# State-space outputs: two groups taken together, full-array products first, then half-array products in turn on two banks

## The diff under test

In `y_phase` groups are taken in pairs (g2 = 0 and 1). For each pair both full-array products are issued first, then the real and imaginary half-array products of the two groups in turn, so that neighbours use different rows and different banks. The waits for both banks move ahead of the first product of a round of four pairs. The strand yields after two pairs instead of after every product, and the plans of four engines (TensorE, ScalarE, VectorE, SyncE; one place in GpSimd's) are written anew for it. The plan's first and later lines also place dense and norm pieces elsewhere. Cut to its core (most plan lines left out):

```diff
 PLAN = {
     "pe": """
...
-d74 s16 d3 s8 d s8 d20
-s16 d3 s8 d s8 d20 s24 d4 s24 d15 s16 d3 s8 d s8 d9 s24 d4 s24 d14 s16 d3 s8 d s8 d10 s24 d2 s3 d s21 d32 s48 d26 p
+d80 s16 d3 s8 d s8 d19 s16
+d3 s8 d s8 d12 s2 d5 s2 d17 s16 d4 s8 d s8 d9 s2 d5 s2 d13 s16 d4 s8 d2 s8 d10 s2 d3 s2 d35 s4 d20 p
...
             def y_phase(p, blk):
+
                 w.wait_ge(l_tt, ("tt", p, blk))
                 w.wait_ge(l_tc, ("tc", p, blk))
                 w.wait_ge(sm_act, ("xb", p, blk))
                 w.wait_ge(vs, ("carry" if p else "xc0", p, blk))
                 for q in range(2):
+                    bank = lambda g2: 7 - g2 - 2 * (blk == 3 and q)
+                    for g2 in range(2):
+                        if blk == 0 and q == 0:
+                            w.wait_ge(an, ("ln", 4 + p, 0, bank(g2) - 6))
+                        elif blk == 3 and q:
+                            w.wait_ge(sm_act, ("xc", p, 3, 7, 1))
+                        else:
+                            w.wait_ge(sm_act, ("yo", p, blk, 0, g2) if q else ("yo", p, blk - 1, 1, g2))
                     for i in range(4):
                         for g2 in range(2):
                             gl = (q * 4 + i) * 2 + g2
-                            bank = 7 - g2 - 2 * (blk == 3 and q)
-                            if i == 0:
-                                if blk == 0 and q == 0:
-                                    w.wait_ge(an, ("ln", 4, 0, bank - 6) if p == 0 else ("ln", 5, 0, bank - 6))
-                                elif blk == 3 and q:
-                                    w.wait_ge(sm_act, ("xc", p, 3, 7, 1))
-                                else:
-                                    w.wait_ge(sm_act, ("yo", p, blk, 0, g2) if q else ("yo", p, blk - 1, 1, g2))
-                            o = PS(bank, i * 128, [[1, 128]])
-                            e.matmul(o, hbuf(4, p).b(o_T + gl * 256, [[1, 128]]), u8(blk, gl), start=True, stop=False)
-                            yield
-                            for im in range(2):
-                                c = gl // 2 * 512 + im * 256
-                                x = e.matmul(o, hbuf(4, p).b(o_C + c, [[1, 128]], g2 * 64, 64), X.b(o_xb + c, [[1, 128]], g2 * 64, 64), start=False, stop=(im == 1))
+                            e.matmul(PS(bank(g2), i * 128, [[1, 128]]), hbuf(4, p).b(o_T + gl * 256, [[1, 128]]), u8(blk, gl), start=True, stop=False)
+                        for im in range(2):
+                            for g2 in range(2):
+                                c = (q * 4 + i) * 512 + im * 256
+                                x = e.matmul(PS(bank(g2), i * 128, [[1, 128]]), hbuf(4, p).b(o_C + c, [[1, 128]], g2 * 64, 64), X.b(o_xb + c, [[1, 128]], g2 * 64, 64), start=False, stop=(im == 1))
                                 if im and i == 3:
                                     x.then_inc(*small_mm(("yp", p, blk, q, g2)))
-                                yield
+                        if i % 2:
+                            yield
```

More of the change, by code:

```diff
@@ L88 @@
     "pe": """
[L89 to L96, removed]
@@ L97 @@
-n d p n d n d n d n d p n d n d n d4 p n d3 n d p d2 p d3 n d p n d2 n d n d p d17 p d2 p d5 p2 d3 p d p d12 n2 d3 n d n d n d2 n d2 n d n d n d n7
-d15 s16 d3 s16 d17 s16 d3 s16 d26 s24 d4 s3 d4 s21 d17 s16 d3 s8 d s8 d9 s24 d4 s24 d15 s16 d3 s8 d s8 d9 s24 d4 s24 d32 s48 d80 p d2 p d2 p d4 p d6 n
-d n d4 n d n d3 n2 d3 n d n d4 n d n d2 n d n d3 n d n d4 n2 d37 p d2 p d6 p d3 p d216 p d9 p d43 p d4 p d43 p2
+d n8 d8 n2 d n2 d n2 d n2 d8 n d n d n d n d n d5 n2 d3 n d52 s8 d6 s16 d5 s8 d6 s16 d5 s8 d7 s16 d5 s8 d8 s16 d6 s8 d7 s16 d4 s8 d10 s16 d5 s8 d6 s16
@@ new lines @@
+d5 s8 d7 n2 s16 n2 d2 n d n d n d n d87 p d2 p d7 p d3 p d9 n d n d n d n d2 n d n d2 n d2 n d2 n d n d6 n2 d12 n d2 n d4 n d n d127 s d78 s d8 s d9 s
+d7 s d14 s d2 s8 d11 s d p d2 p d2 s d3 s8 d3 p2 s17 d4 p d n d3 n p d n d n d2 n p n d2 n d2 n p d n d3 n d2 p d n d n p d4 p d3 n p2 n2 p2 n p2 d3
+p2 d15 p d9 n d n d n d2 n2 d2 n d n d n d2 n2 d5 n d n d2 n2 d2 n d n d5 s2 d22 s4 d s4 d8 s d4 s5 d2 s4 d8 s d4 s5 d3 s4 d11 s d5 s5 d2 s4 d18 p d2
+p d2 p d2 p d2 p d2 p d2 p d2 p d2 p d2 p d2 p d2 p d2 p d2 p d2 p d2 p d11 n d n d2 n2 d2 n d n d n d4 n d n d3 n d3 n d3 n d10 n d2 n d2 n d4 n d126
@@ new lines @@
+p d2 p d7 p d3 p d9 n d n d n d n d2 n d n d2 n d2 n d2 n d n d6 n2 d11 n d3 n d3 n d n d214 p d2 p d7 p d3 p d9 n d n d n d n d2 n d n d2 n d2 n d2 n
+d n d6 n2 d11 n d3 n d3 n d n d214 p d2 p d7 p d3 p d9 n d n d n d n d2 n d n d2 n d2 n d2 n d n d6 n2 d11 n d3 n d n d2 n d80 s16 d3 s8 d s8 d19 s16
+d3 s8 d s8 d12 s2 d5 s2 d17 s16 d4 s8 d s8 d9 s2 d5 s2 d13 s16 d4 s8 d2 s8 d10 s2 d3 s2 d35 s4 d20 p d2 p d6 p d3 p d7 n d p d n p n d p d n2 d2 n d n
+p d n d n d n d6 p n d n d p d p d3 n d p d n d2 n d p d n d16 p d4 p d5 p d p d2 p d p d p d13 n2 d3 n d n d n d2 n d2 n d n d n d n7 d21 s16 d3 s8
@@ L100 @@
+d2 s8 d16 s16 d3 s8 d s8 d28 s2 d5 s2 d12 s16 d9 s8 d2 s8 d9 s2 d5 s2 d13 s16 d9 s8 d s8 d9 s2 d8 s2 d28 s4 d66 p d2 p d2 p d4 p d6 n d n d4 n d n d3
+n2 d3 n d n d4 n d n d2 n d n d3 n d n d4 n2 d37 p d2 p d6 p d3 p d216 p d9 p d43 p d4 p d43 p2
 """,
     "act": """
-e3 n18 e2 n8 e n10 e n2 e n3 s e n2 e s n s e s e2 n2 e n2 e10 s3 e s2 e2 s3 e s2 e2 s3 e s2 e2 s3 e s2 e2 s3 e s2 e2 s3 e s2 e2 s3 e s2 e2 s3 e n2 s2
-n2 e n8 e n5 e n6 e n e14 n2 e n2 e n e n3 e n3 e n2 e n3 e n2 e3 n e n e n2 e n3 e n2 e n4 e n4 e n3 e n2 e37 s6 e2 s3 e s4 e s3 e s2 e s13 e s3 e4 s
@@ L104 @@
[L104 to L111, removed]
+e3 n18 e2 n8 e n10 e n2 e n3 s e n2 e s n s e s e2 n2 e n2 e10 s3 e s2 e2 s3 e s2 e2 s3 e s2 e2 s2 e s3 e2 s e s2 e s2 e2 s3 e s2 e2 s3 e s2 e2 s3 e
@@ new lines @@
+n2 s n2 s n6 e n7 e n4 e n2 e n e13 n2 e n2 e n e n3 e n3 e n2 e n3 e n2 e3 n e n e n2 e n3 e n2 e n4 e n4 e n3 e n2 e37 s6 e2 s3 e s4 e s3 e s2 e s13
+e s3 e4 s e2 s e2 s e2 s e4 s e4 s e s e2 n4 s e q n e2 n q n e n e n q n e n e n q n e2 n3 e q n e n q e2 q e n e q2 e n2 q2 n q2 n10 q2 e n e n e n2
+e n6 e3 q e2 n2 e3 n2 e n e n2 e n2 e n e n4 e2 n e n e n2 e n2 e s2 e n8 e n6 s3 e s7 e s6 e s6 e s7 e s5 e3 s e s e3 s e s e3 s e s e36 n2 e n2 e2
+n2 e n4 e n e n2 e n4 e n e3 n2 e n e n3 e2 n4 e n4 e n3 e n4 e n e20 n2 e n2 e n e n3 e n3 e n2 e n3 e n2 e3 n e n2 e n3 e2 n4 e n4 e n3 e n4 e n e42
@@ new lines @@
+n2 e n2 e n e n3 e n3 e n2 e n3 e n2 e3 n e n2 e n3 e2 n4 e n4 e n3 e n4 e n e42 n2 e n2 e n e n3 e n3 e n2 e n3 e n2 e3 n e n3 e n2 e n2 e n3 e n4 e
+n4 e n3 e23 s4 e s4 e5 s4 e s4 e s2 e s2 e s2 e s e s e3 s e s5 e s4 e s2 e s4 e2 s4 e s4 e s4 e s2 e s2 e4 s4 e s3 e s e4 n2 e n2 e n e q n q n q n2
+e n2 q n e n4 e q n2 e q2 e n q n e n q n e n3 e n2 e n4 e n q n2 e n2 q n e n3 q e q e q2 e q e n2 e3 n2 e2 n2 e2 n2 e n e n e n2 e n e n e n20 e n6
+e4 s2 e s4 e s2 e4 s6 e s2 e5 s3 e s e s2 e s2 e4 s2 e s4 e s4 e s2 e s2 e s e s e4 s4 e s5 e s3 e s e s e s e s e4 s5 e s3 e2 q e q e q e q e q e q e
@@ L112 @@
+q e q e q e q e q e q e q e q e q e q n4 e n2 e n4 e n2 e n4 e n2 e n8 e n2 e n8 e n3 e n e5 n2 e n2 e51 n2 e7 n2 e8 n2
 """,
     "dve": """
-m4 n m n m n2 m n m n m2 n m n m8 g3 n8 g2 s2 g2 s2 g s m s6 g s14 g s5 g s10 g s11 g s10 m g s11 g s14 g s14 g s9 g s m s g s4 g s4 g s3 m g s7 g s5
-g s m s g s9 g s3 m g s7 g s2 m s g s3 g s4 g m2 s8 g s3 m g s7 g s m s2 g s3 g s4 g m s8 g s3 m g s7 g s m s2 g s3 g m g s2 n5 g m n9 g n2 g2 m g2 m
-g3 m g2 m g2 m g2 m g2 m g n3 g n5 g m g n5 g n4 g n4 m g m n3 g n4 g m n3 g n3 g n2 m n g n3 g m g n4 g n4 g2 m g2 m g6 m g7 m g7 m2 g4 m g s18 g m g
@@ L117 @@
[L117 to L124, removed]
@@ L125 @@
-g s9 g s15 g s10 g s6 g s4 g s4 g s2 g22 n5 g n2 g n9 g n3 g n10 g n2 g n6 g n2 g n9 g7 n3 g n5 g n2 g n3 g n4 g n4 g n4 g n4 g n3 g44 n g n2 g n3 g
-n3 g n3 g n2 g n2 g n g n4 g n4 g n4 g n3 g4 n16
+m4 n m n m n2 m n m n m2 n m n m8 g3 n8 g2 s2 g2 s2 g s m s6 g s14 g s5 g s10 g s11 g s10 m g s11 g s14 g s14 g s9 g s m s g s4 g s4 g s3 m g s7 g s4
+g s4 g m s7 g s4 g m s2 g s8 g m s3 g s3 g s2 m2 s4 g s4 g s m s2 g s7 g m s3 g s3 g s2 m s g s7 g s5 g m s5 g s5 g s2 m g s g s n m n9 g n m n4 g n
@@ new lines @@
+g2 m g3 m g3 m g2 m g2 m g2 m g n3 g n5 g m g n5 g n4 g n4 m g n4 g n4 g m2 n2 g n3 g n2 m n g n3 g m g n4 g n4 g2 m g2 m g6 m g7 m g7 m g4 m g s2 m
+s16 g m g s8 m s8 g2 m s15 m g2 m2 g2 m s10 g m g s12 g m g s7 m s4 g s4 g s11 m g s3 g s8 m n s8 n m n17 m n14 m n7 m2 n8 s16 n32 s8 n8 s13 n4 s n8
+s3 g s4 g5 s2 g s5 g s5 g s g s6 g s5 g s4 g m s2 g s6 g s m s2 g s3 g s3 m g s4 g s g2 m g m5 n3 g m n4 g2 n4 g n4 m g n3 g n5 g m n3 g n4 g n m n g
+n4 g n3 m g n g n3 g n g m n3 g n g m g2 m g3 m g2 m g m g3 m g2 m g2 m g2 m g2 m2 g2 m g n3 g n5 g m g n5 g n4 g n4 m g n4 g n4 g m n2 g n4 g n2 m g
@@ new lines @@
+n3 g n3 g n g m n3 g n g m g2 m g m g3 m g2 m g2 m g4 m g2 m g2 m g4 m g2 m g2 m g2 m g2 m g3 m g2 m g2 m g2 m g2 m2 g2 m g n3 g n5 g m g n5 g n4 g n4
```

(12 more changed lines are left out.)

## What the kernel has to compute

```python
def s5_mixer(u, lam_re, lam_im, b_re, b_im, c_re, c_im, d_skip, log_dt, w_glu):
    # u: (B,S,SSM_WIDTH); groups of SSM_GROUP channels share one SSM_STATE complex state
    ...
    bu = jnp.einsum('gpn,bsgn->bsgp', b_bar, ug)                       # (B,S,G,P)
    a_seq = jnp.broadcast_to(lam_bar, (1, s_len) + lam_bar.shape)      # (1,S,G,P)
    ...
    _, states = lax.associative_scan(combine, (a_seq, bu), axis=1)
    y = jnp.einsum('gnp,bsgp->bsgn', cmat, states).real.reshape(bsz, s_len, SSM_WIDTH)
    y = y + d_skip.astype(F32) * uf
    g = jax.nn.gelu(y).astype(u.dtype)
    a, b = jnp.split(g @ w_glu, 2, axis=-1)
    return a * jax.nn.sigmoid(b)
```

## Baseline

| | |
|---|---|
| median of 3 runs | 2451.04 us (2448.33 to 2677.96) |
| profiled execution: its time, its span | 2451.47 us, 2449.6 us |
| TensorE matmul busy | 2311.0 us (94%) |
| VectorE, ScalarE, GpSimd busy | 1287.8, 980.8, 340.1 us |
| TensorE on the chain that ended last | 78% (L427 alone 44%, L451 16%, L794 1%) |
| granted TensorE clock, cores 0 to 7 | 0.981 to 0.985 |

### Profiler output for the unedited kernel

How to read it: one execution, slowest core, us unless ns; L and a number is a source line. 1 busy time by engine, 2 the same in 40 slices (tenths; PEclk the granted TensorE clock), 3 DMA queues, 4 the chain that set the end, 5 groups by cost and what they waited for, 6 DMA issues and landing times.

```text
span 2449.6 us, 33912 instructions; the slowest of 8 cores (2432.3 to 2449.6 us)
## 1 busy us (share of the span) xinstructions
PE 2311.0 (94%) x11137; PEld 1065.5 (43%) x11353; DVE 1287.8 (53%) x2371; ACT 980.8 (40%) x1539; POOL 340.1 (14%) x468
## 2 busy tenths in 40 slices
PE   2899999999889999999999999999997999999997
PEld 0355444444334444444444444444442444444446
DVE  4498364235776462743283236388356873365115
ACT  3534344142683551541162126252475463343111
POOL 0000211022000003100400130002100000331112
PEclk9999999999899999999999999999998999999999
DMA  9767867745525556666756667845667555369632
GB/s 243 158 154 161 149 134 159 158 103 110 155 52 111 131 123 136 127 132 127 140 121 133 127 137 176 165 104 120 114 142 191 111 114 120 62 129 178 99 61 75
DMA packets 143643, 320.90 MB, mean 131 GB/s; under 512 B 54113, under 2 KB 56545, under 8 KB 143474
## 3 DMA queue, kind: packets, MB, share of 16 engines
q0 software_dynamic: 50400, 161.67, 41.1%
q1 hardware_dynamic: 93074, 157.06, 20.5%
HBM read 445.41 MB, written 36.49 MB: 197 GB/s over the span
## 4 chain that ended last, share of the span: by engine, by line
PE 78%; DVE 9%; issue 4%; DMA 4%; SPq 3%; ACT 3%; DVEq 0%; POOL 0%; ACTq 0%; another core or an unknown queue 0%; POOLq 0%
PE ps L427 44%; PE ps L451 16%; PE ps L577 4%; DVE xT_sb L1379 2%; PE ps L473 2%; PE ps L545 2%; DVE xT_sb L1279 2%; PE ps L561 2%; PE ps L633 1%; PE ps L491 1%; DMA ring<-win_r 1%; PE ps L515 1%; PE ps L794 1%; PE ps L503 1%; DVE HB L1379 1%
## 5 line engine op out<-in xcount | busy, mean ns | idle before, releaser
L427 PE MATMUL ps<-HA,ring 128*128 128x512 bf16 x2755 | 625.4, 382 | 38.8 <-DMA ring<-win_r 23.7
L427 PE MATMUL ps<-HB,ring 128*128 128x512 bf16 x2756 | 627.0, 382 | 16.2 <-ACT HB L1046 7.8
L451 PE MATMUL ps<-Ureg,ring 128*128 128x512 bf16 x2408 | 541.8, 380 | 7.8 <-DVE sqt L1219 1.9
L1206 DVE TENSOR_TENSOR Ureg<-ps,Ureg 128x512 bf16<-128x512 f32 x352 | 242.7, 690 | 486.8 <-PE ps L427 473.2
L846 ACT ACTIVATE Ureg<-ps 128x512 bf16<-128x512 f32 x352 | 209.0, 596 | 593.6 <-PE ps L427 592.5
L427 PEld LDWEIGHTS ps<-HA,ring 128*128 128x128 bf16 x2816 | 274.5, 98 | 370.6 <-issue 48.4
L427 PEld LDWEIGHTS ps<-HB,ring 128*128 128x128 bf16 x2816 | 275.0, 98 | 349.2 <-issue 28.3
L451 PEld LDWEIGHTS ps<-Ureg,ring 128*128 128x128 bf16 x2464 | 240.7, 98 | 295.6 <-issue 9.9
L1760 POOL DMA_DIRECT2D ring<-win_r x176 | 93.9, 533 | 1154.8 <-PE ps L427 943.5
L870 ACT ACTIVATE Yreg<-ps 128x512 f32<-128x512 f32 x112 | 66.7, 596 | 352.2 <-PE ps L451 338.7
L1219 DVE TENSOR_TENSOR sqt<-ps,Yreg 128x512 bf16<-128x512 f32 x98 | 67.6, 690 | 251.5 <-ACT Yreg L870 248.2
(11 more groups left out here) (205 smaller groups left out, 1891.6 us busy)
## 6 DMA issues: line engine op xcount, KB each, us to landing
ring<-win_r POOLq DMA_DIRECT2D x176, 512.0 KB, 6.2
ring<-ada_r SPq DMA_DIRECT2D x128, 512.0 KB, 4.5
ring<-wout_r POOLq DMA_DIRECT2D x112, 352.0 KB, 5.2
Xs_scr<-xT_sb SPq DMA_DIRECT2D x24, 512.0 KB, 7.7
xT_sb<-Xs_scr SPq DMA_DIRECT2D x24, 512.0 KB, 6.5
xT_sb<-xT SPq DMA_DIRECT2D x32, 256.0 KB, 9.7
ring<-glu_r POOLq DMA_DIRECT2D x16, 512.0 KB, 5.8
outT<-xT_sb SPq DMA_DIRECT2D x24, 256.0 KB, 7.2
```

The source lines that it names most:

```text
L427: i = e.matmul(PS(bank), rb(("win", s, p, m), k * 256 + which * 128), h_at(s, p, k, nn * 512), start=(k == 0), stop=(k == 7))
L451: i = e.matmul(PS(base + nn), rb(key, kk * 128), u_at(m, nn), start=(m == 0), stop=(m == NM - 1))
L1206: e.tensor_tensor(out=u_at(m, nn), in0=PS(bank), in1=u_at(m, nn), op=ALU.mult).then_inc(*gt(("gate", s, p, m, nn)))
```

## Timing with the edit

Run time stayed within half a per cent, up by 0.41%.

The changed kernel takes 2462.3 us (median), the kernel before 2451.65 us: a ratio of 1.0041, with a 95% interval of 1.0025 to 1.0056. It is slower by 0.4%, where 0.6% less was forecast. In some executions of most kernels the cores of one die ran at a lower clock; the ratios, and the times given for the kernels of the experiments, leave these out.

A forecast was written before the change was run, and what follows sets the result against it. TensorE was taken to bound the kernel where the change acts. Of 14 to 19 us saved on products it took 17, gave back about 2, moved dense pieces neutral: 2436 us, 0.6% less, range 2427 to 2451.

The forecast's parts named there:

- the step that read too much into a busy engine: Where the change acts, TensorE, busy 29.68 of 30 us, bounds the kernel, so what the state products save shortens the stretch.
- as long as VectorE's scan keeps up: Condition on TensorE's saving shortening the stretch; VectorE was busy 25.25 of 30 us there.
- gave back 2 us for it: Last block: a faster TensorE reaches its wait for the scan's output on ScalarE earlier (already 2.81 us); about 2 us lost.
- The moved dense pieces should be neutral: Dense pieces placed elsewhere by the change: no cost, with a few microseconds of luck either way.
- The saving of the products: Output products: halved changes between full- and half-array shape take a pair from 0.754 to 0.535 or 0.455 us; 14 to 19 us.
- The way to the other side that I named: Output products: changing the half of the rows costs as much as a shape change; adds 6 to 13 us, about 2461 us.

The follow-up runs named there:

- short scan: Last level of the scan's way down left out on VectorE, all eight blocks: ratio 0.9928 with new product order and old plan, 0.9970 in the kernel before.

## Review

### Why the prediction was wrong

**The main cause.** The change is two changes: a cheaper order of the output products, and new plans that weave them into the dense matmuls. The order alone, with the old plan, makes the kernel faster (ratio 0.9957). The new plan alone, with the old order, makes it slower (1.0127, 28.5 us in the second layer's mixer stage). Together they give 1.0041: the new plans turned a gain into a loss, and they are the main cause. In that stage, averaged over the cores, TensorE's work at full clock (busy time less the part that a lower clock adds) fell by 22.4 us (551.7 - 14.2 to 536.6 - 21.5), its idle time rose by 21.4 us (23.6 to 45.0), and the lower clock took 7.3 us more (14.2 to 21.5): 6.3 us longer in all. In the slowest core of each profiled execution the stage took 576.2 us before and 585.3 after, which is 9.1 of the 10.2 us by which the span grew.

**What bounds the kernel there: the step that read too much into a busy engine.** TensorE was busy 29.68 of 30 us in the scan, so I let every microsecond saved there shorten the kernel, "as long as VectorE's scan keeps up", and gave back 2 us for it. It did not keep up: under the old plan the order alone took 19.4 us of work at full clock off TensorE and added 13.2 us of idle time. From the first state product to the last output product a pass took 157.4 and 163.7 us before and 157.0 and 160.7 us after, with 10 us less product time in each pass. With one level of the scan left out (and so part of the carried states) the new order shortened the first pass's stretch by 10.2 us; with the full scan and the same plan by only 4.6. In the first pass, then, VectorE's scan and TensorE were nearly in balance, although VectorE was busy only 25.25 of 30 us. That its operations depend on each other, with the gates of the dense matmuls between them, is the likely reason, and no run isolates it. In the second pass the scan hardly bound: leaving the level out gave 1.8 us there.

**What is behind the scan.** The prediction had no term for the way of the last outputs through DRAM into the GLU, the product that reads them. Before, 16 to 17 us of dense work lay between the second pass's last output product and its GLU, and TensorE waited 2.5 us for the reload. The new plan leaves 7.6 to 8.6 us of time there, 3.6 of it work in core 0, and 20 dense pieces instead of 26 in the first pass. TensorE then waited 18.4 us for the reload in the slowest core (both passes), and the second GLU ran at a granted clock of 0.89 instead of 0.97 (core 0). The faster products add to it without the new plan: with the old plan the wait for the second pass's reload was 7.7 us. With the reload read in rows of 2 KB instead of 256 B (the GLU then works on permuted inputs) the stage of the changed kernel was 9.0 us shorter, and the kernel took about 14 us less, 2448 us in two executions; the eight transfers issued in 4.30 us instead of 11.23. The Trainium skill, in DMA: Bandwidth & Descriptors, section Specifications, gives 512 B as the smallest transfer for line rate; the traces agree in direction, as the same bytes in 2 KB rows took the first pass's wait in the slowest core from 7.4 us to none.

**"The moved dense pieces should be neutral" is the step that gave the wrong sign.** With the old order in both, the new plan cost 28.5 us in the stage: 18.2 us idle and 11.0 us lost clock, at nearly the same work. Of the idle time 11.4 us lie between the last outputs and the end of the GLUs, 5.2 in the first pass's states and outputs. I read the plans' lines in the diff as a consequence of the new steps, and priced them at nothing. With the new order the plan costs 11.7 us (569.9 to 581.6).

**The saving of the products was right, and a little low.** I expected 14 to 19 us and took 17; a pair of groups (two full-array and four half-array products) went from 0.754 to 0.434 us, which is 20.5 us in 64 pairs. The two row halves on two banks do overlap: four half-array products take 0.28 to 0.29 us, where one takes 0.22, or about 0.02 us a step. The Trainium skill, in TensorEngine Tiling (Array Packing), section Key Properties, says that a change of tiling mode drains TensorE and a change of tile does not; the traces agree by their steps (0.15 to 0.17 us between full and half array, 0.02 us between the two halves).

**The way to the other side that I named was not the one.** I gave the slower side to a price of changing the half of the rows, as dear as a change of shape. That it named 2461 us is luck: the traces show no such price, with 0.02 us a step where it wanted 0.16.

**What stays open.** Which placement in the new plan costs most is not shown. Moving the state-space work six dense pieces earlier as a block made the kernel slower still (2470.14 us), so the late start alone is not it. No run exchanged the plan of one engine alone, so how the 28.5 us divide among the engines' plans is not shown. Reading the reload in rows of 2 KB was not tried with the old plan.

### What to carry to other kernels

- An engine that is 99% busy is not yet the bound: ask whether another engine's chain is nearly as long (here VectorE's scan, in a stretch of 157 us of which VectorE was busy 122), and ask what waits next once the busy engine is faster. Of 19.4 us saved on TensorE, 5.4 us reached the stage under the old plan.
- When a diff moves other work as well, price the move by itself: count the pieces that cover each transfer (26 to 20, and 17 to 8 us here), before calling it neutral.
- To use half-array products, issue the full-array ones together and alternate the halves of the rows on two banks; the pair with two changes of shape fewer took 0.32 us less.

### What the runs showed of the hardware

Long waits were followed by a lower clock, but idle time in a stage does not give the lost clock. With the old order, the new plan brought 18.2 us more idle time and 11.0 us more lost clock; with the old plan, the new order brought 13.2 us more idle time and 0.7 more lost clock. In the changed kernel single waits of 4 us and then a row of waits of 0.5 us in the second GLU went with a granted clock of 0.89 over 67 us, where the kernel before had 0.97 over 59 us. Two windows of the changed kernel's second GLU, core 0, right behind these waits and 23 us later, at granted clocks of 0.50 (1.2 GHz) and 1.00 (2.4 GHz), with 6 and 11 products started in 2 us of full work:

```profile
2067.00:2069.00 2.00, 2.00 (x6) 0.67 (x5) 0.00 (x0) 0.00 (x0) 0.00 (x0) 0.50 0.00 0
2090.00:2092.00 2.00, 2.00 (x11) 0.88 (x9) 0.69 (x1) 0.60 (x1) 0.65 (x1) 1.00 1.08 217
```

The clock also fell where TensorE did not wait. The last outputs of the second pass are 16 groups in a row. In the old order they took 6.3 us without a wait, the granted clock was 0.50 from 2038 to 2040 us, right behind them, and 1.00 again from 2042 us on. In the new order they took 3.5 us, and the clock stayed at 1.00. The stretches from the last output product to the GLU, core 7, kernel before and then new order with the plan of before:

```profile
2037.80:2054.20 16.40, 16.40 (x73) 7.16 (x73) 2.07 (x3) 3.62 (x5) 1.06 (x2) 0.91 0.96 199
2024.90:2040.00 15.10, 15.10 (x77) 6.88 (x76) 2.08 (x3) 4.62 (x8) 1.06 (x2) 1.00 0.71 166
```

Averaged over the cores that is 2.2 us of lost clock in this stretch in the old order and none in the new, and 2.8 and none with the short scan. The new order is thus worth a little more here than its shorter products.
